# The decay's 16 weight columns of an input projection ride in zero columns of the first query head

**Trace summary.** The page is one execution under the profiler, slowest core; times in us unless marked ns, Lnnn a source line. Parts: engine busy times, 40 slices in busy tenths (PEclk is TensorE's granted clock), DMA queues, the critical chain, the costliest instruction groups (busy, mean ns, idle before and its releaser), DMA issues.

```text
span 2029.8 us, 47242 instructions
## 1 busy us (share of the span) xinstructions
PE 2000.2 (99%) x15700; PEld 1832.7 (90%) x15700; DVE 1426.3 (70%) x3078; ACT 1345.9 (66%) x3166; POOL 402.8 (20%) x358
## 2 busy tenths in 40 slices
PE   8999999999999999999999999999999999999998
PEld 8997999999999888888899969999999998888886
DVE  6864589688887666666678544997888876666666
ACT  6742566899999555555576334669999985555554
POOL 0332066422222000000004310763222220000000
PEclk9999999999999999999999999999999999999999
DMA  6422445444444556555543124454444445555554
GB/s 237 137 83 79 154 163 176 162 164 161 165 164 158 191 205 229 198 191 188 201 150 126 65 90 160 166 186 161 163 155 163 165 166 186 196 197 186 195 198 155
DMA packets 49622, 336.76 MB, mean 166 GB/s; under 512 B 5760, under 2 KB 8448, under 8 KB 9600
## 3 DMA queue, kind: packets, MB, share of 16 engines
q1 hardware_dynamic: 49536, 335.62, 48.3%
HBM read 334.54 MB, written 1.05 MB: 165 GB/s over the span
## 4 chain that ended last, share of the span: by engine, by line
PE 95%; DVE 2%; ACT 2%; DMA 1%; issue 0%; ACTq 0%; DVEq 0%
PE ps L911 12%; PE ps L913 12%; PE ps L912 12%; PE ps L941 11%; PE ps L942 11%; PE ps L943 11%; PE ps L484 3%; PE ps L485 3%; PE ps L486 3%; PE ps L921 1%; PE ps L922 1%; PE ps L841 1%; PE ps L500 1%; PE ps L502 1%; PE ps L501 1%; PE ps L617 1%
## 5 line engine op out<-in xcount | busy, mean ns | idle before, releaser
L911 PE MATMUL ps<-h_t_hi,expert_hi 128*128 128x256 f32 x2048 | 590.7, 288 | 0.3
L912 PE MATMUL ps<-h_t_lo,expert_hi 128*128 128x256 f32 x2048 | 578.5, 282 | 0.0
L913 PE MATMUL ps<-h_t_hi,expert_lo 128*128 128x256 f32 x2048 | 578.3, 282 | 0.0
L2118 POOL TENSOR_TENSOR expert_lo<-w_ring,expert_hi 128x512 fp32r<-128x512 f32 x204 | 286.1, 1412 | 688.9 <-ACT expert_hi L1131 688.3
L911 PEld LDWEIGHTS ps<-h_t_hi,expert_hi 128*128 128x128 f32 x2048 | 391.7, 191 | 1.3 <-ACT ps L1142 0.6
L941 PE MATMUL ps<-expert_hi,act_hi 128*128 128x512 f32 x1008 | 392.1, 389 | 0.0
L942 PE MATMUL ps<-expert_lo,act_hi 128*128 128x512 f32 x1008 | 392.1, 389 | 0.0
L943 PE MATMUL ps<-expert_hi,act_lo 128*128 128x512 f32 x1008 | 392.1, 389 | 0.0
L912 PEld LDWEIGHTS ps<-h_t_lo,expert_hi 128*128 128x128 f32 x2048 | 392.0, 191 | 0.0
L913 PEld LDWEIGHTS ps<-h_t_hi,expert_lo 128*128 128x128 f32 x2048 | 391.6, 191 | 0.0
L1131 ACT CAST expert_hi<-w_ring 128x512 fp32r<-128x512 f32 x512 | 309.0, 617 | 85.3 <-PE ps L913 65.1
(11 more groups left out here) (330 smaller groups left out, 3153.7 us busy)
## 6 DMA issues: line engine op xcount, KB each, us to landing
w_ring<-u_t SPq DMA_DIRECT2D x128, 1024.0 KB, 4.9
w_ring<-v_t SPq DMA_DIRECT2D x128, 1024.0 KB, 4.9
w_ring<-w_in SPq DMA_DIRECT2D x30, 1024.0 KB, 4.9
w_ring<-w_q SPq DMA_DIRECT2D x16, 1024.0 KB, 5.0
w_ring<-w_out SPq DMA_DIRECT2D x6, 1024.0 KB, 5.1
big<-xconst SPq DMA_DIRECT2D x14, 238.0 KB, 7.3
big<-w_out SPq DMA_DIRECT2D x2, 1024.0 KB, 4.9
big<-keys SPq DMA_DIRECT2D x2, 1024.0 KB, 6.9
```

Of the source, the lines that this page charges most:

```text
L911: pe.matmul(o, w_hi[:, c, :], HTH[:, d, :], start=d == 0, stop=False)
L912: pe.matmul(o, w_hi[:, c, :], HTL[:, d, :], start=False, stop=False)
L913: mm = pe.matmul(o, w_lo[:, c, :], HTH[:, d, :], start=False, stop=d == DC - 1)
L2118: pool.tensor_tensor(EL[:, m % 4, :], RING[:, m // 4, (m % 4) * 512:(m % 4 + 1) * 512], EH[:, m % 4, :].bitcast(F32), ALU.subtract).then_i ...
```

**Starting point.**

| | us |
|---|---|
| three runs | 2037.13, 2030.54, 2042.09 |
| their median | 2037.13 |
| the profiled execution's own time | 2031.68 |
| its span in the trace | 2029.8 |

**Reference program.**

```python
RWKV_SIZES = (384, 384, 384, 64, 64, 128)
GLA_HEADS, GLA_DK, GLA_DV, GLA_GATE_LORA = 4, 48, 96, 16
GLA_SIZES = (192, 192, 384, GLA_GATE_LORA, 384)      # q, k, v, gk_d, g

for l in range(DEPTH):                               # DEPTH = 2
    h = rms_norm(x, norm_mix[l])                     # x: (1, 256, 1024)
    z = h @ w_in[l]
    z_ret, z_rwkv, z_gla = _split(z, GROUP_SIZES)
    o_ret  = retention_mixer(...)
    o_rwkv = rwkv7_mixer(...)
    o_gla  = gla_mixer(...)                          # uses the 16 columns gk_d:
                                                     #   gk = log_sigmoid(gk_d @ gk_up + gk_bias) / 16
    x = x + concat([o_ret, o_rwkv, o_gla]) @ w_out[l]
    h = rms_norm(x, norm_ffn[l])
    x = x + peer_ffn(h, ...)                         # the expert stage
return rms_norm(x, norm_final)
```

**Patch.** The weights lie in HBM as before. Once groups 5 and 6 have landed, GpSimd adds the 16 decay columns of group 5 into the 16 zero columns behind the first query head in group 6. Group 5 then has one block, so two quarters; the groups behind it begin in place 2 of the four places for quarters. The decay's channels come out of group 6 in partitions 48 to 63 and are copied to `FM` (`big`) by ScalarE with the 48 query rows above them; the matmul with `gk_up` takes 64 rows, of which the first 48 are zero, loaded as two pieces of their own. That matmul moves from behind group 6 into the middle of group 7, and VectorE adds the decay's bias behind `kk_units` where it did so ahead of it.

```diff
-XC_PIECES, SM_PIECES, ROW_PIECES = 7, 2, 3
+XC_PIECES, SM_PIECES, ROW_PIECES = 7, 4, 3
+HALF, GKD, GKD_ROW = 5, 16, 48
...
+        def quarters(i):
+
+            return range(2 if i == HALF else 4)
+
+        def quarters_before(i):
+
+            return 4 * i - (2 if i > HALF else 0)
+
+        def place(i, m):
+
+            return (m + 2) % 4 if HALF < i < N_IN else m
...
 # SyncE: parameters, and the ring's loads
-                    w = N_SMALL // SM_PIECES
-                    s = slice(w * i, w * (i + 1))
-                    dma = sp.dma_start(SM[:, s], small[l, :, s])
+                    to, rows_of, s = ((slice(0, P), slice(0, P), slice(0, 384)), (slice(0, P), slice(0, P), slice(384, W_GK)),
+                                      (slice(0, GKD_ROW), slice(GKD, 64), slice(W_GK, N_SMALL)), (slice(GKD_ROW, 64), slice(0, GKD), slice(W_GK, N_SMALL)))[i]
+                    dma = sp.dma_start(SM[to, s], small[l, rows_of, s])
...
+                    if n == HALF + 2:
+                        sp.wait_ge(gkd_moved, 1)
...
 # TensorE, split_products
-                for m in range(4):
+                for m in quarters(i):
+                    if i == HALF + 2 and m == 2:
+                        gk_up()
                     pe.wait_ge(*lows_made(i, m))
-                    w_hi_m = EH[:, m, :].rearrange("p (c n) -> p c n", c=4)
-                    w_lo_m = EL[:, m, :].rearrange("p (c n) -> p c n", c=4)
+                    w_hi_m = EH[:, place(i, m), :].rearrange("p (c n) -> p c n", c=4)
+                    w_lo_m = EL[:, place(i, m), :].rearrange("p (c n) -> p c n", c=4)
...
 # TensorE, gk_up
-                pe.wait_ge(mixed, 6)
+                pe.wait_ge(proj_out, 7)
                 for b in range(2):
-                    mm = pe.matmul(PS[:, 5, b * 256:(b + 1) * 256], SM[0:16, W_GK + b * P:W_GK + (b + 1) * P], FM[0:16, 11, :],
+                    mm = pe.matmul(PS[:, 5, b * 256:(b + 1) * 256], SM[0:64, W_GK + b * P:W_GK + (b + 1) * P], FM[0:64, 11, :],
...
                 group(6)
-                gk_up()
                 kk_spread()
                 group(7)
...
 # ScalarE
-                act.wait_ge(w_done, 4 * i - 3 + m)
-                act.copy(EH[:, m, :], whole_block(SPLIT[i])[:, m * 512:(m + 1) * 512]).then_inc(w_hi, 1)
+                act.wait_ge(w_done, quarters_before(i) - (0 if i == N_IN else 3 - m))
+                act.copy(EH[:, place(i, m), :], whole_block(SPLIT[i])[:, m * 512:(m + 1) * 512]).then_inc(w_hi, 1)
...
+                if i == HALF + 1:
+                    act.wait_ge(gkd_moved, 1)
...
-                    ins = act.copy(RAW[:, g % 2, :, 1:257], ps)
+                    n = 1 if g == HALF else 2
+                    ins = act.copy(RAW[:, g % 2, 0:n, 1:257], ps[:, 0:n, :])
                 elif g == 6:
+                    act.copy(FM[0:64, 11, :], ps[0:64, 0, :])
                     ins = act.mul(GQK[:, 0:2, :], ps, float(GDK) ** -0.5)
...
 # VectorE, mix(g) and its list
-                link(dve.tensor_tensor(TMP[:, 0:2, :], r[:, :, 0:256], r[:, :, 1:257], ALU.subtract))
-                for b in range(2):
+                blocks = 1 if g == HALF else 2
+                link(dve.tensor_tensor(TMP[:, 0:blocks, :], r[:, 0:blocks, 0:256], r[:, 0:blocks, 1:257], ALU.subtract))
+                for b in range(blocks):
...
                 w_lows(7)
+                kk_units()
                 gla_biases()
-                kk_units()
                 rows_of_a()
...
 # GpSimd
                 pool.sem_inc(folded, 1)
+                pool.wait_ge(*loaded(HALF))
+                pool.wait_ge(*loaded(HALF + 1))
+                pads = RING[:, 0, 0:1024].rearrange("p (d n) -> p d n", d=DC)[:, :, GKD_ROW:64]
+                gkd = RING[:, 1, 1024:2048].rearrange("p (d n) -> p d n", d=DC)[:, :, 0:GKD]
+                pool.tensor_tensor(pads, pads, gkd, ALU.add).then_inc(gkd_moved, 1)
```

More of the change, by code:

```diff
@@ L286, in trunk @@
         w_hi, w_lo, w_done = sem("w_hi"), sem("w_lo"), sem("w_done")
+        gkd_moved = sem("gkd_moved")
         q_out, sc_done, sc_out = sem("q_out"), sem("sc_done"), sem("sc_out")
@@ L302, in trunk @@
         ring_landed = [ring0_landed, ring1_landed]
+        def quarters(i):
[4 more added lines that the diff above has]
+            return (m + 2) % 4 if HALF < i < N_IN else m
         def lows_made(i, m):
-            return w_lo, 4 * i + m + 1
+            return w_lo, quarters_before(i) + m + 1
         def freed(n):
             if n in SPLIT:
-                return lows_made(SPLIT.index(n), 3)
+                return w_lo, quarters_before(SPLIT.index(n) + 1)
             return res_done, n - N_IN + 1
@@ L324, in group_done @@
         def group_done(n):
-            return w_done, 4 * SPLIT.index(n) + 4
+            return w_done, quarters_before(SPLIT.index(n) + 1)
         def u_lows_made(m, j, few):
@@ L494, in split_rows @@
                         pe.wait_ge(*lows_made(i, m))
-                        w_hi_m = EH[:, m, :].rearrange("p (c n) -> p c n", c=2)
-                        w_lo_m = EL[:, m, :].rearrange("p (c n) -> p c n", c=2)
+                        w_hi_m = EH[:, place(i, m), :].rearrange("p (c n) -> p c n", c=2)
+                        w_lo_m = EL[:, place(i, m), :].rearrange("p (c n) -> p c n", c=2)
                         for c in range(2):
@@ L1127, in u_split @@
                 if first and m < 4:
-                    act.wait_ge(w_done, 4 * len(SPLIT) - 3 + m)
+                    act.wait_ge(w_done, quarters_before(len(SPLIT)) - 3 + m)
                 else:
@@ L1515, in w_low @@
             def w_low(i, m):
-                dve.wait_ge(w_hi, 4 * i + m + 1)
-                dve.tensor_tensor(EL[:, m, :], whole_block(SPLIT[i])[:, m * 512:(m + 1) * 512], EH[:, m, :].bitcast(F32), ALU.subtract).then_inc(w_lo, 1)
+                dve.wait_ge(w_hi, quarters_before(i) + m + 1)
+                dve.tensor_tensor(EL[:, place(i, m), :], whole_block(SPLIT[i])[:, m * 512:(m + 1) * 512], EH[:, place(i, m), :].bitcast(F32), ALU.subtract).then_inc(w_lo, 1)
             def w_lows(i):
-                for m in range(4):
+                for m in quarters(i):
                     w_low(i, m)
@@ L1528, in mix @@
                 r = RAW[:, g % 2, :, :]
-                link(dve.tensor_tensor(TMP[:, 0:2, :], r[:, :, 0:256], r[:, :, 1:257], ALU.subtract))
-                for b in range(2):
+                blocks = 1 if g == HALF else 2
+                link(dve.tensor_tensor(TMP[:, 0:blocks, :], r[:, 0:blocks, 0:256], r[:, 0:blocks, 1:257], ALU.subtract))
+                for b in range(blocks):
                     n = 2 * g + b
[L1532 to L1536, removed]
+                    link(dve.scalar_tensor_tensor(FM[:, n, :], TMP[:, b, :], COLS[:, C_MU + n:C_MU + n + 1], r[:, b, 1:257], ALU.mult, ALU.add))
                 dve.sem_inc(mixed, 1)
@@ L2048, in _ @@
                         else:
-                            dve.wait_ge(w_done, 4 * Q_AT - 1 + f)
+                            dve.wait_ge(w_done, quarters_before(Q_AT) - 1 + f)
                         xs = X[:, t, f * 512:(f + 1) * 512]
@@ L2199, in _ @@
                 for m in range(4):
-                    pool.wait_ge(w_hi, 4 * i + m + 1)
+                    pool.wait_ge(w_hi, quarters_before(i) + m + 1)
                     s = slice(m * 512, (m + 1) * 512)
```

**Estimate beforehand.** TensorE was taken as dense, with VectorE almost gapless beside it: of at most 5.8 us saved, about 1 us was to remain over both layers. With the spread of earlier runs, the forecast was 2035.5 us, from 2029 to 2041.

**After the run.** The edit hardly moved the run time (+0.42%).

The changed kernel takes 2038.45 us (median of 20 runs) and the kernel before 2031.35 us (median of 20 runs): 1.0042 times the time before, with a 95% interval from 1.0028 to 1.0055. It is slower by 7.1 us. Eight of its 20 runs lie between 2042.49 and 2049.26 us and twelve between 2036.49 and 2038.77, and before the change three of 20 lie above 2037; the medians of the lower runs alone, 2037.36 and 2031.32 us, are 6.0 us apart.

What follows compares the result with a forecast made beforehand.

Steps and rivals of the forecast that it cites:

- the sum by stages: Chain from group 6 to group 9: per layer between 1.5 us faster and 0.8 us slower, over both layers about 1 us faster.
- what the removed matmuls are worth: Group 5 on TensorE: 24 matmuls fewer per layer, at most 2.9 us, or 5.8 us over both layers.
- VectorE takes most of it back at group 6: Ahead of group 6: VectorE loses only two low parts, so TensorE restarts about 1.25 us earlier instead of 2.9 us.
- an idle stretch was priced at its own length: Ahead of group 6: TensorE waits for the rest of 2.9 us; matmuls counted at 0.12 us each, full granted clock.
- the late bias: Decay's matmul behind half of group 7, near 62.3 us: VectorE waits, its bias comes some 0.5 to 1 us later.
- a gain upstream: Gain at group 6 largely given back through bias, gate functions and low parts of groups 8 and 9; at best 1.5 us per layer.
- The level of the kernel before: Runs of before spread from 2030.54 to 2042.09 us, more than the change can move; hence no change beyond 0.5%, chance 0.85.

**Why the prediction was wrong.**

Forecast was no change, 2035.5 us with a range from 2029 to 2041, and the sum by stages said about 1 us of gain. Measured was a loss of 7.1 us: 2038.45 us against 2031.35 before, 0.42% slower. That 2038.45 lies in the range is luck, for the range was laid around a level of the kernel before that was some 4 us too high.

**The main cause.** TensorE, which was dense before, now stands still twice in each layer for 2 us, and behind each gap it runs at half clock for 3 to 4 us, which loses another 1.5 us: 3.5 us a gap. The weights come in 15 groups, and TensorE can start on one only when VectorE has made its low parts (what is left of a weight when its rounded high part is subtracted). One gap is ahead of group 6, since the removed matmuls let TensorE arrive before VectorE has the low parts. The other is ahead of group 9, since the matmul that uses the decay moved from behind group 6 into the middle of group 7, and VectorE's chain from that matmul to the low parts of group 9 is 2.0 us longer than TensorE's own work from there to group 9. The removed matmuls save 2.9 us, so they all but pay for the first gap, and the second is the loss. The runs bear the sum out. The table has the change of the stretch that holds the whole projection, from TensorE's first transposition of `h` to the first matmul of the units behind the last group, in layer 0 and in layer 1, against the kernel before:

| | us by the sum | us measured |
|---|---|---|
| the change: both gaps, 2.9 us saved | +4.1 | +3.5 and +3.7 |
| matmuls put back, only the second gap | +3.5 | +3.3 and +3.5 |
| the decay's matmul ahead of group 7, only the first gap | +0.6 | -0.9 (no half clock) and +0.6 |
| low parts of group 6 made ahead of VectorE's other work, only the second gap | +0.6 | +0.6 and +0.8 |
| both moves, neither gap (a new one of 1.24 us) | -1.7 | -1.7 and -1.7 |

In whole times: 2038.45 us for the change, 2038.22 with the matmuls put back, 2031.14 and 2032.49 with one gap cured, 2028.74 with both, against 2031.35 before.

**Right: what the removed matmuls are worth.** 24 matmuls of 0.12 us, 2.9 us per layer, was the forecast's ceiling. Group 5 did end 2.9 us earlier, and with both gaps cured by order alone (the decay's matmul ahead of group 7, VectorE's low parts of group 6 ahead of other work) the kernel took 2028.74 us, 2.6 us below the time before.

**Right: VectorE takes most of it back at group 6.** The forecast said that TensorE would start on group 6 1.25 us earlier and wait for the rest. It started at 51.32 us instead of 52.32, after 1.95 us of idling.

**Wrong, the step that failed: an idle stretch was priced at its own length.** The stretches of the kernel before from which the forecast was made show the granted clock at 1.00, and the sum took 0.12 us for every matmul and nothing for the clock, at most 0.8 us of loss in a layer. Behind the gap at 49.4 us the granted clock was 0.50 for 3.4 us, behind the one at 76.3 us 0.55 for 3.8 us: at 0.21 us for a matmul that loses about 1.5 us each, four times in two layers, 6 us. With 16 unused matmuls put into each gap the clock stayed at 1.00 and the time fell from 2038.45 to 2033.69 us; at most 1.0 us a layer was left of the loss, near the forecast's 0.8. The Trainium skill, in "TensorE: Matmul & The Clock Gate", section "What's actually happening", says that the matrix unit's clock is gated by how busy it has been lately, and is either 1.2 or 2.4 GHz; the two levels are those of this trace, 0.50 and 1.00.

**Wrong in size: the late bias.** The forecast saw that the decay's matmul would hold VectorE up, and put the decay's bias, which VectorE adds behind it, 0.5 to 1 us later. It came 2.8 us later (64.09 against 61.28 us). Group 6 ended at 58.6 us where the forecast had 56.8: 1.5 us of that is the half clock, which delays the matmul itself, the rest the later start on group 6. With VectorE reordered so that group 6 has no gap, the bias came at 60.94 us.

**Wrong in kind: a gain upstream cannot mend this gap.** The forecast set 1.5 us of gain at group 6 against some loss behind. But both chains to group 9, TensorE's own and VectorE's, start from the decay's matmul. It started at 62.93 us in the changed kernel, at 62.68 with the matmuls put back, and at 59.77 with the low parts of group 6 made first; group 9 started 15.4 us later in all three, and the gap ahead of it was 1.99 to 2.00 us in all three. Before the change that matmul started at 58.23 us and group 9 at 75.74: TensorE had the spread of the norms, all of group 7 and the rest still ahead of it, 17.5 us, and VectorE caught up meanwhile. The two starts, before the change:

```profile
58.23 1.13 PE L530 MATMUL ps<-big 16*128 16x256 f32 x4
...
75.74 0.36 PE L500 MATMUL ps<-expert_hi,h_t_hi 128*128 128x256 f32 x1
```

**The level of the kernel before was misread.** The three runs (2030.54 to 2042.09 us) were taken to hide any effect of this size. Of 20 runs 17 lie within 1.3 us, near the profiled execution's 2031.68 us and not near the median of the three, so an effect of 7 us shows plainly. That the difference would stay under 0.5% came out, at 0.42%, but its interval reaches 0.55%, and the sum by stages had not seen the loss.

**What stays open.** The sum gives 4.1 us for the change and 3.5 to 3.7 were measured. In layer 0 the remainder lies in group 9: from its start to the first matmul behind it TensorE took 7.41 us (78.32 to 85.73) against 6.45 before (75.74 to 82.19), so the half clock costs 1.0 us net there and not 1.5, since before the change TensorE waited inside that group for low parts. The half clock followed 9 of the 10 gaps of 1.94 to 2.00 us in the traces of these kernels; what spared the tenth was not tried.

**What to carry to other kernels.**

Where one engine is dense, price a wait twice: its length, and the clock behind it; a gap of 2 us in TensorE's stream here cost 3.5 us. When work is removed from the dense engine, look for the engine that feeds the next tile, and reorder that engine's list (here, low parts ahead of other work) in the same change. When an operation moves later in one engine's list, follow both chains that leave it to where they meet again: if the other engine's is longer, the gap is fixed, and nothing won upstream shortens it.

**What the runs showed of the hardware.**

A gap of TensorE of 1.94 to 2.00 us was followed by a granted clock of 1.2 GHz (0.50) for 3 to 4 us in 9 cases of 10; the tenth, of 1.95 us ahead of 28 matmuls in the next 3.4 us, was followed by 1.00. A gap of 1.24 us ahead of the decay's matmul (1.25 in layer 1) was followed by 1.00.

The clock also fell where no such gap stood ahead of it. In layer 1 of the changed kernel's profiled execution TensorE made small matmuls of 64 rows and 32 or 64 columns, with no idling but 0.20 us, and from about 1174 us, where these ended, the granted clock was 0.50, until 1187 us. The same work before the change, in the one execution traced, kept 1.00. These stretches, of before and then of after:

```profile
1164.00:1178.00 14.00, 12.78 (x144) 10.87 (x139) 4.14 (x10) 5.57 (x11) 10.04 (x10) 1.00 0.00 1
```
```profile
1172.00:1186.00 14.00, 13.10 (x74) 10.53 (x73) 3.17 (x7) 5.42 (x11) 8.97 (x9) 0.58 0.01 1
```

From the units to the second turning of `h` that layer then took 85.85 us instead of 79.98 (layer 0 of the same execution, without the drop: 79.73). These 5.9 us are the step by which the profiled execution lies above the median. The clock fell behind the same matmuls in two of the other profiled executions: in layer 0 of the kernel with the gaps filled and in layer 1 of the kernel with the decay's matmul ahead of group 7, where the same way took 85.70 and 85.77 us. The first of these:

```profile
164.00:174.00 10.00, 9.77 (x34) 7.71 (x35) 1.18 (x3) 2.66 (x7) 5.62 (x5) 0.50 0.00 0
```
So 3 of the 14 layers traced have this drop. The change does not touch that work; what decides was not tried, and whether the drop comes more often with the change is not shown.
